# Up weights of the experts loaded from ScalarE's queue, with changed order in projection, attention, decays and the first expert loads

**Trace summary.** The page is one execution under the profiler, slowest core; times in us unless marked ns, Lnnn a source line. Parts: engine busy times, 40 slices in busy tenths (PEclk is TensorE's granted clock), DMA queues, the critical chain, the costliest instruction groups (busy, mean ns, idle before and its releaser), DMA issues. The chain is left out here.

```text
span 1608.9 us, 46302 instructions
## 1 busy us (share of the span) xinstructions
PE 1302.8 (81%) x19436; PEld 991.5 (62%) x19437; DVE 663.6 (41%) x1598; ACT 467.2 (29%) x968; POOL 120.2 (7%) x108
## 2 busy tenths in 40 slices
PE   7998899987787676667789979999878776676665
PEld 6887687765555454445578877777555554454444
DVE  6666856662222111112285767666522221111112
ACT  4456755441111100100145566554411111100101
POOL 2002630000000000000010035200000000000000
PEclk9999999999999999999999999999999999999997
DMA  9531135499999999999954310445999999999996
GB/s 343 200 121 53 14 110 197 165 372 412 424 426 429 427 429 429 428 428 429 408 211 158 106 56 2 157 174 214 375 399 413 426 429 428 428 429 428 429 428 265
DMA packets 76747, 490.60 MB, mean 305 GB/s; under 512 B 12878, under 2 KB 15462, under 8 KB 52070
## 3 DMA queue, kind: packets, MB, share of 16 engines
q1 hardware_dynamic: 76646, 489.16, 74.7%
HBM read 488.09 MB, written 1.05 MB: 304 GB/s over the span
## 5 line engine op out<-in xcount | busy, mean ns | idle before, releaser
L2029 PE MATMUL ps<-ring,arena 128*32 128x128 f32 x5632 | 194.7, 296 | 85.2 <-DMA ring<-in_expert_w_gate_dram 72.8
L2029 PEld LDWEIGHTS ps<-ring,arena 128*32 128x32 f32 x5632 | 172.2, 119 | 115.7 <-DMA ring<-in_expert_w_gate_dram 76.1
L2109 ACT ACTIVATE arena<-ps 128x128 f32<-128x128 f32 x66 | 18.3, 277 | 525.0 <-PE ps L2029 525.0
L2258 DVE TENSOR_SCALAR arena<-cst,arena 128x128 f32 x132 | 39.8, 344 | 231.4 <-issue 225.9
L2029 PE MATMUL ps<-arena 128*32 128x128 f32 x2688 | 91.6, 292 | 38.4 <-DMA arena<-in_expert_w_gate_dram 32.6
L468 POOL TENSOR_TENSOR small<-small,cst 128x8 f32<-128x8 f32 (+1 forms) x21 | 27.5, 1309 | 1230.9 <-DVE small L718 457.6
L2029 PEld LDWEIGHTS ps<-arena 128*32 128x32 f32 x2688 | 80.7, 118 | 52.9 <-DMA arena<-in_expert_w_gate_dram 38.3
L1995 PE MATMUL ps<-xn,arena 128*32 128x256 f32 x1088 | 73.9, 389 | 42.5 <-DVE arena L2204 41.7
L1786 DVE TENSOR_TENSOR w_low<-ring,w_high 128x512 fp32r<-128x512 f32 x126 | 85.7, 705 | 51.9 <-ACT w_high L1710 51.9
L2051 PE MATMUL ps<-ring,arena 128*32 128x256 f32 x1440 | 89.0, 387 | 12.7 <-DMA ring<-in_expert_w_down_dram 12.6
L1710 ACT ACTIVATE w_high<-ring 128x512 fp32r<-128x512 f32 x126 | 77.2, 634 | 74.3 <-PE ps L1646 62.0
(11 more groups left out here) (373 smaller groups left out, 2495.3 us busy)
## 6 DMA issues: line engine op xcount, KB each, us to landing
ring<-in_expert_w_up_dram SPq DMA_DIRECT2D x44, 2048.0 KB, 39.7
ring<-in_expert_w_down_dram SPq DMA_DIRECT2D x44, 2048.0 KB, 40.5
ring<-in_expert_w_gate_dram SPq DMA_DIRECT2D x42, 2048.0 KB, 40.2
ring<-in_w_in_dram SPq DMA_DIRECT2D x28, 2048.0 KB, 7.9
arena<-in_expert_w_up_dram SPq DMA_DIRECT2D x20, 2048.0 KB, 41.5
arena<-in_expert_w_gate_dram SPq DMA_DIRECT2D x20, 2048.0 KB, 40.3
arena<-in_expert_w_down_dram SPq DMA_DIRECT2D x20, 2048.0 KB, 42.0
ring<-in_w_out_dram SPq DMA_DIRECT2D x4, 2048.0 KB, 8.3
```

Of the source, the lines that this page charges most:

```text
L2029: ins = pe.matmul(bank_b[32 * g:32 * g + 32, u * P:(u + 1) * P], xg[:, c], spare[:, c, g] if from_tenth else w[:, u, c, g], start=(c == 0) ...
L2258: v.tensor_scalar(selw[:, t], bcast(cst[:, bass.ds(r * CAP + K_IOTA, CAP)].unsqueeze(1), [P, 4, CAP]), posn[:, t, bass.ds(e, 1)], weight[: ...
```

**Timings so far.**

| what | before |
|---|---|
| median of 3 runs | 1612.89 us (1607.84 to 1615.69) |
| the profiled execution | 1610.73 us |
| its span in the trace | 1608.9 us |
| TensorE matmul busy | 1302.8 us (81%) |
| VectorE / ScalarE busy | 663.6 us (41%) / 467.2 us (29%) |
| moved by DMA | 490.60 MB, mean 305 GB/s |
| expert stage, 360 to 700 us | DMA share 1.00, 424 GB/s, TensorE 245.77 of 340 us |
| projection, 40 to 80 us | DMA share 0.56, TensorE 39.70 of 40 us |

**Computes.**

```python
for l in range(DEPTH):                       # DEPTH = 2
    h = _rmsnorm(x, attn_norm_w[l])
    (g_qkv, g_z, g_b, g_a, d_q, d_k, d_v, c_q, c_k, c_v, gate_raw) = _split_cols(h @ w_in[l])
    y_a = _gdn_mixer(...)                    # bidirectional gated DeltaNet, decays exp(gc_i - gc_j)
    y_b = _diff_mixer(...)                   # differential attention, rotary
    y_c = _gqa_mixer(...)                    # grouped-query attention, q/k norm, rotary
    ...
    x = x + merged @ w_out[l]
    x = x + _hier_moe(_rmsnorm(x, ffn_norm_w[l]), ...)
return _rmsnorm(x, final_norm_w)

# _hier_moe: top-1 of 4 groups, top-2 of its 8 experts, then for every block of an expert e
return (jax.nn.silu(xblk @ w1[e]) * (xblk @ w3[e])) @ w2[e]   # w1 gate, w3 up, w2 down: 1024 x 512 each
```

**Change tried.** The loads of up leave SyncE's list; ScalarE issues them, each after the last job of the expert whose slot it takes over. The first-layer hand-over issues two `w_in` units in the same way. The tenth slot is loaded in two halves, the first of them earlier; the last expert's down matrix is loaded in two halves with a semaphore each. In the projection two narrow (256-column) chunks share one place of the buffer of high parts, so that heads and squares of the first unit move. In attention VectorE's steps are put in another order, with one wait on another semaphore; in the DeltaNet all four decay differences are made by VectorE, none by ScalarE.

```diff
+    HALVED = 3 * ((N_EXPERTS - 1) % SETS) + 2
+    m_land_half = sem("expert_landed_second_half")
...
+        if n == HALVED:
+            sp.dma_start(dst[:, :, 0:2], src[:, :, 0:2]).then_inc(m_land[n], 16)
+            sp.dma_start(dst[:, :, 2:4], src[:, :, 2:4]).then_inc(m_land_half, 16)
+        else:
+            sp.dma_start(dst, src).then_inc(m_land[n], 16)
+
+    def load_tenth(sp, l, half):
+
+        w = expert_w_gate.rearrange("l e (p c) f -> (l e) p c f", c=KC)
+        src = w[bass.ds(l * N_EXPERTS + SETS, 1)].rearrange("o p c f -> p o c f")
+        dst = tenth[:, :].rearrange("p (o c f) -> p o c f", o=1, c=KC)
+        part = slice(4 * half, 4 * half + 4)
+        sp.dma_start(dst[:, :, part], src[:, :, part]).then_inc(m_land[3 * SETS], 16)
...
+    NARROW = streamed_b.index(U_CKV) * KC
+    def place_of(q):
+        if NARROW <= q < NARROW + KC:
+            return 2 + (q - NARROW) // 2, 256 * (q % 2)
+        return (q if q < NARROW else q - NARROW - KC) % 6, 0
...
-            if q >= 6:
-                act.wait_ge(b_used, q - 5)
-            act.activation(b_w_hi[:, q % 6, 0:cols], unit8(u)[:, c, 0:cols], ACT.Copy).then_inc(b_hi, 1)
+            if held_by(q) is not None:
+                act.wait_ge(b_used, held_by(q) + 1)
+            act.activation(high_b(q), unit8(u)[:, c, 0:cols], ACT.Copy).then_inc(b_hi, 1)
...
-                    if s >= 2:
+                    if s in (4, 5):
+                        v.wait_ge(c_prob, s - 1)
+                    elif s >= 2:
                         v.wait_ge(c_y, s - 1)
...
-                    if s + 1 < STEPS:
+                    if s + 1 < STEPS and s != 3:
                         weigh(s + 1)
...
-                        pe.wait_ge(e_d_act, 2)
+                        pe.wait_ge(e_d, 4)
...
-                for G in range(2):
+                for G in range(4):
                     v.wait_ge(e_gr, G + 1)
...
+                sp.wait_ge(h_used, 2 * KC)
+                load_tenth(sp, l, 1)
                 sp.wait_ge(h_xn, NT)
                 sp.wait_ge(h_kept, 1)
-                load_expert(sp, l, SETS, 3 * SETS)
+                load_tenth(sp, l, 0)
...
-                    sp.wait_ge(m_gu, sp.snap(ended))
-                    load(i, 3 * k + 1)
                     sp.wait_ge(m_down, sp.snap(ended))
                     load(i, 3 * k + 2)
...
                     for c in range(4):
+                        if c == 2 and 3 * k + 2 == HALVED:
+                            pe.wait_ge(m_land_half, landing)
...
+                def refill_up(i, k):
+
+                    n = 3 * k + 1
+                    if not isinstance(i, int) or i < FULL - 1 or (i == FULL - 1 and k < N_EXPERTS % SETS):
+                        load_expert(act, l, (i + 1) * SETS + k, n)
+                    elif i == FULL and l + 1 < depth:
+                        load_unit(act, l + 1, n)
+
                 act.wait_ge(h_nb, 1)
-                jobs(act, job)
+                jobs(act, job, whole=FULL - 1, ended=refill_up)
```

More of the change, by code:

```diff
@@ L431, in load_expert @@
             w = (expert_w_gate, expert_w_up)[n % 3].rearrange("l e (p c) f -> (l e) p c f", c=KC)
-            dst = (tenth[:, :] if n == 3 * SETS else expert_slot(n)).rearrange("p (o c f) -> p o c f", o=1, c=KC)
+            dst = expert_slot(n).rearrange("p (o c f) -> p o c f", o=1, c=KC)
         else:
@@ L436, in load_expert @@
         src = w[bass.ds(l * N_EXPERTS + e, 1)].rearrange("o p c f -> p o c f")
-        sp.dma_start(dst, src).then_inc(m_land[n], 16)
+        if n == HALVED:
[9 more added lines that the diff above has]
+        sp.dma_start(dst[:, :, part], src[:, :, part]).then_inc(m_land[3 * SETS], 16)
     def chain(eng, s):
@@ L484, in encoder_trunk, with high_b, held_by @@
     chunks_b = [(u, j, 256 if u == U_CKV else 512) for u in streamed_b for j in range(KC)]
+    NARROW = streamed_b.index(U_CKV) * KC
[3 more added lines that the diff above has]
+        return (q if q < NARROW else q - NARROW - KC) % 6, 0
+    def high_b(q):
+        n, at = place_of(q)
+        return b_w_hi[:, n, at:at + chunks_b[q][2]]
+    def held_by(q):
+        return max((p for p in range(q) if place_of(p)[0] == place_of(q)[0] and (chunks_b[p][2] == 512 or place_of(p) == place_of(q) or chunks_b[q][2] == 512)),
+                   default=None)
     used_at.update({u: (b_used, KC * (n + 1)) for n, u in enumerate(streamed_b)})
@@ L548, in project_tensor @@
             pe.wait_ge(b_lo, q + 1)
-            w, w_low = b_w_hi[:, q % 6, 0:cols], w_lo[u % UNITS][:, c * 512:c * 512 + cols]
+            w, w_low = high_b(q), w_lo[u % UNITS][:, c * 512:c * 512 + cols]
             for t in range(NT):
@@ L562, in project_tensor @@
                 ins.then_inc(b_ba, 1)
-            if c == KC - 1 and n >= 1:
+            if q == NARROW + KC + 1:
+                for t in range(NT):
+                    heads(t)
+            if c == KC - 1 and n >= 2:
                 for t in range(NT):
@@ L619, in project_scalar @@
                 w_high(q)
+            if q == NARROW + KC:
+                for t in range(NT):
+                    squares_of(t)
             if c == 3:
                 for t in range(NT):
-                    if n in (1, 2):
-                        squares_of(2 * (n - 1) + t)
+                    if n == 2:
+                        squares_of(2 + t)
                 for t in range(NT):
@@ L711, in w_low @@
             v.wait_ge(b_hi, q + 1)
-            v.tensor_tensor(w_lo[u % UNITS][:, c * 512:c * 512 + cols], unit8(u)[:, c, 0:cols], b_w_hi[:, q % 6, 0:cols].bitcast(F32),
+            v.tensor_tensor(w_lo[u % UNITS][:, c * 512:c * 512 + cols], unit8(u)[:, c, 0:cols], high_b(q).bitcast(F32),
                             ALU.subtract).then_inc(b_lo, 1)
@@ L741, in project_vector @@
                 w_low(q)
-            if n >= 1 and c in (3, 6):
+            if q in (NARROW + KC - 1, NARROW + KC):
+                rope(q - NARROW - KC + 1)
+            if n >= 2 and c in (3, 6):
                 rope(2 * (n - 1) + c // 6)
@@ L1098, in weigh @@
                     ins.then_inc(c_prob, 1)
-                work = {0: [(convolve, 0, 0), (convolve, 0, 1)], 1: [(convolve, 1, 0), (convolve, 1, 1)], 2: [(l2norm, 0)],
-                        3: [(convolve, 2, 0, range(3))], 4: [(convolve, 2, 1, range(3))], 5: [(l2norm, 1)]}
+                work = {0: [(convolve, 0, 0), (convolve, 0, 1)], 1: [(convolve, 1, 0), (convolve, 1, 1)], 2: [(l2norm, 0), (convolve, 2, 0, range(3)), (weigh, 4), (convolve, 2, 0, range(3, TAPS))],
+                        3: [(l2scale, 0)], 4: [(convolve, 2, 1, (1,))], 5: [(convolve, 2, 1, (3,))], 6: [(l2scale, 1)]}
                 def decay_sums():
@@ L1106, in decay_sums @@
                     v.tensor_tensor(kdec, gtot, gc, ALU.subtract).then_inc(e_gcc, 1)
-                work_after = {6: [(decay_sums,)], 2: [(l2scale, 0)], 3: [(convolve, 2, 0, range(3, TAPS))], 4: [(convolve, 2, 1, range(3, TAPS))], 5: [(l2scale, 1)]}
+                work_after = {3: [(convolve, 2, 1, (0,))], 4: [(convolve, 2, 1, (2,))], 5: [(convolve, 2, 1, (4,)), (l2norm, 1)], 6: [(decay_sums,)]}
                 weigh(0)
@@ L1371, in _ @@
                 act.activation(kdec, kdec, ACT.Exp).then_inc(e_small, 1)
[L1372 to L1378, removed]
-                def decays(G):
[L1382 to L1393, removed]
+                def decays(G):
+                    act.wait_ge(e_d, G + 1)
+                    act.activation(E[:, G], E[:, G], ACT.Exp).then_inc(e_e, 1)
+                for G in range(4):
+                    decays(G)
                 for d in range(2):
@@ L1517, in spread @@
                     ins.then_inc(e_xb_dve, 1)
-                v.wait_ge(e_m, 4)
+                v.wait_ge(e_m, 2)
                 for d in range(2):
@@ L1529, in _ @@
                 v.wait_ge(e_kk, 4)
+                v.wait_ge(e_m, 4)
                 for n in range(1, LEVELS + 1):
@@ L1828, in gate_up, with jobs @@
             return pair.rearrange("p (u c g f) -> p u c g f", u=2, c=KC, g=4)
-        def jobs(eng, body, apart=0):
+        FULL = N_EXPERTS // SETS
+        def jobs(eng, body, apart=0, whole=FULL, ended=None):
             J = eng.alloc_register(f"jobs{l}")
@@ L1841, in of_expert @@
                     eng.reg_add(J, J, 1)
+                if ended is not None:
+                    ended(i, k)
             for i in range(apart):
@@ L1845, in jobs @@
                     of_expert(i, k)
-            with eng.Fori(apart, N_EXPERTS // SETS) as i:
+            with eng.Fori(apart, whole) as i:
+                for k in range(SETS):
+                    of_expert(i, k)
+            for i in range(whole, FULL):
                 for k in range(SETS):
@@ L2021, in job @@
                         if from_tenth:
-                            pe.wait_ge(m_land[3 * SETS], 16)
+                            pe.wait_ge(m_land[3 * SETS], 32)
                         elif k == 0 and u == 0:
```

**Predicted.** It took DMA transfers to set the pace in the expert stage and TensorE ahead of it. From 1612.9 us it took 5 and 10 us off and added 7, about 1605 us, range 1594 to 1615.

**Effect.** The edit cost 0.7% of the run time.

The kernel after takes 1622.27 us (median of 20 runs, 1615.54 to 1629.08), the kernel before 1610.92 us (20 runs, 1607.84 to 1616.72). The ratio is 1.007 with a 95% interval of 1.0057 to 1.0082: slower by about 11 us. The profiled executions have spans of 1608.9 and 1621.2 us, 12.3 us apart.

What follows compares the result with a forecast made beforehand.

Steps and rivals of the forecast that it cites:

- the price of the order of landings: Expert stage, both layers: early up matrices delay the last gate by up to 4.84 us; priced 3.5 us each, 7 in all.
- the steady part: Middle of the expert stage: DMA engines full at 433 GB/s, 14.5 us per expert; same bytes, so no gain expected.
- The gain ahead of the experts: Stretch before each expert stage, TensorE-limited: narrow chunks, attention order and decays save about 5 us per layer, 10 in all.
- issuing half of the tenth slot's gate weights earlier: Start of expert stage: one MB moved into underfilled DMA slices saves 2.4 us per layer, about 5 us in all.
- halving the last down matrix: Last expert's down product: claimed to help nothing, as that product already started without a DMA wait.
- The prediction's strongest way to a slower kernel: TensorE's stage gains 1 us per layer, the opening nothing, both tails pay in full: about 1621 us; slower given 0.12.

**Why the prediction was wrong.**

It forecast 1605 us, 8 us below the 1612.9 us that it started from (1610.92 us over 20 runs); the kernel takes 1622.27 us, 11 us more than before, and outside the range. The main cause of the outcome is the second queue for the up weights: with up given back to SyncE and all else of the change kept, the kernel took 1601.67 us in place of 1622.27, so this one part costs 20.6 us, and put alone into the kernel before it cost 19.9 us. All the rest of the change gains 9.4 us.

The step that failed is the price of the order of landings, 3.5 us in each layer, 7 in all. The direction was seen: up of later experts lands early and pushes the last gate back by up to one matrix, 4.84 us. The size was taken from the last expert alone, as if TensorE came to it with nothing left over. What the runs showed is a lag that builds up in the middle of the stage. The transfers kept their rate, 427 GB/s with one queue and with two, but up landed 13.8 us after its issue and gate 40.2 us after. So up matrices sat in the slots for nearly two experts, and gate and down of the next expert came later. From the eleventh job on, jobs that took 11 to 12 us with one queue took 14 to 17 us, and four jobs later TensorE was a whole expert, 15 us, behind.

That the steady part would neither gain nor lose because the bytes are the same held for the transfers and not for TensorE. The last expert matrix landed 430.8 us after the first refill of an expert slot in layer 0 with two queues and 429.0 us with one, in layer 1 437.7 and 436.3 us. But what TensorE still had to do then took 13.1 us in place of 3.1 in layer 0, and 8.8 in place of 3.6 in layer 1. These 15.2 us more of work left over, with 3.2 us of later landings, make up the 11.8 and 6.5 us by which the two expert stages were longer. In layer 1 the loss is smaller: the last job there ran without waiting, in 10.8 us where with one queue it took 14.4. In layer 0 the last three jobs ran at about that pace with one queue too (11.3, 11.0 and 12.3 us), so nothing was won back.

Of the 20.6 us most is this order and little the later issue. With the second queue carrying down, whose issue is not later than before, the kernel lost 16.3 us against one queue. With one queue and up issued only at the end of the job it lost 3.9 us. And with the second queue kept and each up issued yet one job later, the kernel became 6 us faster, not slower, since the lead was shorter. The prediction did not price the later issue at all. It shows as DMA engines that run dry early in the stage: the slice from 370 to 380 us moved 375 GB/s with up issued late in one queue, 431 GB/s with up issued after its product.

The gain ahead of the experts, forecast as 5 us per layer, was right for layer 1: 355.5 us against 360.1, 4.6 us less. TensorE's wait for a low part in the projection fell from 3.1 to 0.2 us, and the attention line's waits fell from 5.5 to 4.2 us; how much of the 4.6 us each part of the change gives was not measured. For layer 0 no gain can be read: it reached the first refill of an expert slot at 366.1 us where the kernel before took 364.6, and the other kernels with the same code took 361.5 to 364.7. Single executions differ by that much there, so its share stays open.

The 5 us in all for issuing half of the tenth slot's gate weights earlier were not measured by themselves. All parts beside the second queue were forecast at 15 us and gave 9.4, so these terms together were too large by some 6 us. That halving the last down matrix would help nothing is supported by the trace: the last down product starts with no wait for DMA in the kernel after as well.

The prediction's strongest way to a slower kernel, no gain ahead of the experts and a full matrix of delay at the end of both layers, was not the way it came: the gain was there, and the loss was three times the price. That its 1621 us is close to the measured 1622.27 us is luck.

**What to carry to other kernels.**

Where transfers set the pace, the order in which they land is part of the schedule, and one queue in order of need kept it here for free. The second queue added no bandwidth (427 GB/s with one and with two); it let its loads overtake, and every matrix that landed early held a slot and delayed one that was needed sooner. When pricing such a move, follow the stock of landed buffers over the whole stage, and ask two things of its end: when the last transfer lands, and how much work the consumer has left then. Here the first moved by 1.8 and 1.4 us, and the second by 10.0 and 5.2 us.

**What the runs showed of the hardware that was not expected.**

A load that was alone on its queue took 13.8 to 14.0 us (medians) from issue to landing whichever matrix it carried, up or down, while the other queue's loads stayed at 40 us. At 427 GB/s for all, 2,048 KB in 13.8 us are 152 GB/s, 36% of the rate and not half of it. The landing time holds the latency of the issue too: a load of 8.5 KB took 1.9 us in the kernel before. Without that, as an estimate, the share is 41%.
